# A two-layer decoder step on eight cores: instructions reordered in three stages, a third bank and a seventh gather buffer for the decode caches

## What was changed

GpSimd makes only two small constants ahead of the entry of layer 0; the other tables are set and loaded behind the entry's roots, and TensorE waits for them ahead of phase C. In phase A ScalarE's square of tile t + 5 and VectorE's scaling of tile t + 4 are emitted earlier in the step, and groups of the block before come ahead of the norm. In phase C the gated output of the step before comes ahead of the window branch, and the row sums stay behind it. In decode the transposes go round three PSUM banks, which moves small results from bank 6 to bank 7; a seventh buffer takes the gather of sample 5, seven gathers and two windows are emitted in the attention, VectorE's decode setup goes behind the first copies, and the eight weight pieces are emitted together ahead of the loop over pairs.

```diff
 def pool_setup(e, P):
     e.memset(P.onesb[:], 1.0).then_inc(q.s, q.up())
     e.memset(P.nhalf[:], -0.5).then_inc(q.s, q.up())
+    e.wait_ge(q.s, q.k)
+
+def pool_tables(e, P):          # called behind pool_enter of layer 0
...
-        e.dma_start(out=P.VCX[0:127, g, 65:97], in_=D['c_ov_p']).then_inc(c.s, c.dma())
-    e.wait_ge(c.s, c.k)
+        e.dma_start(out=P.VCX[0:127, g, 65:97], in_=D['c_ov_p']).then_inc(c.s, c.dma('tables'))
@@ act_phase_a
         act_a_ht(e, P, l, t + 4)
+        if t > 0:
+            act_a_square(e, P, l, t + 5)
         if tt == 1 and b > 0:
             act_a_norm(e, P, l, b - 1)
...
-        act_a_square(e, P, l, t + 5)
@@ dve_phase_a
+        dve_a_h(e, P, l, t + 4)
         e.wait_ge(P.act_a.s, P.act_a.at((l, 'hsq', t)))
         e.tensor_reduce(P.SS[t % 2], ...)
-        dve_a_h(e, P, l, t + 4)
...
+        early = [it for it in a_items(t) if it[0] < b]
+        for it in early:
+            dve_a_group(e, P, l, it)
         dve_a_norm(e, P, l, t)
         for it in a_items(t):
-            if it[1] != 'sq':
+            if it[1] != 'sq' and it not in early:
                 dve_a_group(e, P, l, it)
@@ dve_phase_c
         dve_c_compressed(e, P, l, qt + 1)
+        if qt > 0:
+            dve_c_output(e, P, l, qt - 1)
         if 0 <= qt < NT:
             dve_c_branch(e, P, l, qt, 2, 'w', 6)
         if qt > 0:
-            dve_c_output(e, P, l, qt - 1)
+            dve_c_rows_sum(e, P, l, qt - 1)
@@ pool_sample_rows
-    for n in range(3):
-        pool_gather(e, P, l, 0, n)
...
-    for n in range(3, 5):
+    for n in range(ROW_ONCE):       # ROW_ONCE = 5
         pool_gather(e, P, l, 0, n)
...
+    e.wait_ge(P.dve_s.s, P.dve_s.at((l, 'mix')))
+    e.wait_ge(q.s, q.k)
+    for G in range(2):
+        pool_window(e, P, l, G)
+    pool_gather(e, P, l, 0, ROW_ONCE)
+    e.wait_ge(P.pe_c2.s, P.pe_c2.at((l, 'sc', NT - 1, 'w', 1, NT - 1)))
+    pool_gather(e, P, l, 0, ROW_ONCE + 1)
@@ pool_gathers
-    pool_gather(e, P, l, 0, 5)
-    for G in range(2):
-        pool_window(e, P, l, G)
-    for n in range(6, N):
+    for n in range(7, N):
         pool_gather(e, P, l, 0, n)
     for u in range(4):
         pool_gather(e, P, l, 1, u)
+    if l + 1 < DEPTH:
+        e.wait_ge(P.pe_q.s, P.pe_q.at((l, 'u', NG - 1)))
+        for kc in range(5):
+            pool_w_in(e, P, l + 1, kc)
+        e.wait_ge(P.pe_q.s, P.pe_q.at((l, 'pv', NG - 1)))
+        for kc in range(5, 8):
+            pool_w_in(e, P, l + 1, kc)
     for u in range(NU):
...
         if u + 4 < NU:
             pool_gather(e, P, l, 1, u + 4)
-        if l + 1 < DEPTH:
-            pool_w_in(e, P, l + 1, u)
@@ pe_q_transposes (and the copies of it on ScalarE and VectorE)
+Q_BANK = (0, 1, 6)
+def q_bank(n, j):
+    return Q_BANK[(4 * n + j) % 3]
-        ps = bfv(P.PS[j % 2])
+        ps = bfv(P.PS[q_bank(n, j)])
```

More of the change, by code:

```diff
@@ L258, in pool_setup @@
     q = P.pool_setup
-    D = P.D
     e.memset(P.onesb[:], 1.0).then_inc(q.s, q.up())
     e.memset(P.nhalf[:], -0.5).then_inc(q.s, q.up())
+    e.wait_ge(q.s, q.k)
+def pool_tables(e, P):
+    q = P.pool_setup
+    D = P.D
+    c = P.cast_const
     e.memset(P.KA[:], 0.0).then_inc(q.s, q.up())
@@ L264, in pool_setup @@
     e.memset(P.VCX[:], 1.0).then_inc(q.s, q.up())
-    c = P.cast_const
     e.dma_start(out=P.TRI4[:], in_=D['c_tri4']).then_inc(c.s, c.dma())
@@ L899, in act_phase_a @@
             act_s0(e, P, l)
-        act_a_square(e, P, l, t + 5)
-        if t == 0:
+            act_a_square(e, P, l, t + 5)
             e.wait_ge(P.dve_a.s, P.dve_a.at((l, 'half')))
@@ L1689, in pe_phase_c @@
 def pe_phase_c(e, P, l):
+    if l == 0:
+        e.wait_ge(P.cast_const.s, P.cast_const.at('tables'))
     done = 0
@@ L1818, in dve_c_output, with dve_c_rows_sum @@
     e.tensor_tensor(P.MIXt[pb][:, 4:8, :], po, P.SZCt[pb], ALU.mult).then_inc(d.s, d.up((l, 'o', qt)))
-    XT = P.XTc[pb]
+def dve_c_rows_sum(e, P, l, qt):
+    d = P.dve_c2
+    XT = P.XTc[qt % 2]
     for nb in range(2):
@@ L1870, with ac_turn, ac_index @@
 NAC = 6
+ROW_ONCE = 5
+def ac_turn(br, n):
+    return N - 1 + n if br == 1 else n if n < ROW_ONCE else n - 1
+def ac_index(br, n):
+    return NAC if br == 0 and n == ROW_ONCE else ac_turn(br, n) % NAC
 def pool_gather(e, P, l, br, n):
-    i = br * N + n
-    g = P.gather[i % NAC]
+    i = ac_index(br, n)
+    g = P.gather[i]
     src = P.D['cache_cmp'] if br == 0 else P.D['cache_slc']
[L1877 to L1880, removed]
+    before = ac_turn(br, n) - NAC
+    if i < NAC and before >= N - 1:
+        e.wait_ge(P.pe_k.s, P.pe_k.at((l, 'pv', before - N + 1)))
+    elif i < NAC and before >= 0:
+        e.wait_ge(P.pe_q.s, P.pe_q.at((l, 'xt', before if before < ROW_ONCE else before + 1, 3)))
     if br == 0:
@@ L1885, in pool_gather @@
         at = P.PLACE[:, n:n + 1]
-    e.indirect_dma_start(out=P.AC[i % NAC], out_offset=None, in_=src[:, :],
+    e.indirect_dma_start(out=P.AC[i], out_offset=None, in_=src[:, :],
                          in_offset=bass.IndirectOffsetOnAxis(ap=at, axis=0)).then_inc(g.s, g.dma((l, br, n)))
@@ L1907, in pool_gathers @@
         e.wait_ge(P.pe_k.s, P.pe_k.at((l, 'xt', u)))
-        ac = P.AC[(N + u) % NAC].rearrange("p (r x) -> p r x", r=16)
+        ac = P.AC[ac_index(1, u)].rearrange("p (r x) -> p r x", r=16)
         e.memset(ac[:, :, 127:128], 1.0).then_inc(q.s, q.up((l, 'one', u)))
@@ L1917, in pool_gathers @@
             pool_gather(e, P, l, 1, u + 4)
-        if l + 1 < DEPTH:
-            pool_w_in(e, P, l + 1, u)
+Q_BANK = (0, 1, 6)
+def q_bank(n, j):
+    return Q_BANK[(4 * n + j) % 3]
 def pe_q_transposes(e, P, l, n):
     p = P.pe_q
-    s = n % 4
-    e.wait_ge(P.gather[n % NAC].s, P.gather[n % NAC].at((l, 0, n)))
+    k = ac_index(0, n)
+    e.wait_ge(P.gather[k].s, P.gather[k].at((l, 0, n)))
     for j in range(4):
         kv, hf = divmod(j, 2)
-        if j >= 2 or n > 0:
-            m, jj = (n, j - 2) if j >= 2 else (n - 1, j + 2)
-            if j % 2 == 0:
+        if 4 * n + j >= 3:
+            m, jj = divmod(4 * n + j - 3, 4)
+            if jj % 2 == 0:
                 e.wait_ge(P.act_q.s, P.act_q.at((l, 'xt', m, jj)))
@@ L1936, in pe_q_transposes @@
                 e.wait_ge(P.dve_q.s, P.dve_q.at((l, 'xt', m, jj)))
-        ps = bfv(P.PS[j % 2])
+        ps = bfv(P.PS[q_bank(n, j)])
         for rr in range(8):
             c0 = (hf * 8 + rr) * 256 + kv * 128
-            i = e.transpose(ps[:, rr * 128:(rr + 1) * 128], P.AC[n % NAC][:, c0:c0 + 128], P.identb[:])
+            i = e.transpose(ps[:, rr * 128:(rr + 1) * 128], P.AC[k][:, c0:c0 + 128], P.identb[:])
         i.then_inc(p.s, p.up((l, 'xt', n, j)))
@@ L1976, in pe_q_attend @@
     e.wait_ge(P.dve_q.s, P.dve_q.at((l, 'kc', G)))
+    if G == 2:
+        e.wait_ge(P.dve_t.s, P.dve_t.at((l, 'place', 0)))
     for s in range(4):
-        i = e.matmul(PS[6][0:127, s * 8:(s + 1) * 8], P.KC2s[:, s * 127:(s + 1) * 127], P.QTZ[:, 4 * G + s, :], start=True, stop=True)
+        i = e.matmul(PS[7][0:127, 128 + s * 8:136 + s * 8], P.KC2s[:, s * 127:(s + 1) * 127], P.QTZ[:, 4 * G + s, :], start=True, stop=True)
     i.then_inc(p.s, p.up((l, 'sc', G)))
@@ L2024, in act_q_exp @@
     e.wait_ge(P.pe_q.s, P.pe_q.at((l, 'sc', G)))
-    e.activation(P.PTs[0:127, :], P.PS[6][0:127, 0:32], AF.Exp, scale=0.125).then_inc(a.s, a.up((l, 'exp', G)))
+    e.activation(P.PTs[0:127, :], P.PS[7][0:127, 128:160], AF.Exp, scale=0.125).then_inc(a.s, a.up((l, 'exp', G)))
 def act_sample_cmp(e, P, l):
@@ L2034, in act_sample_cmp @@
                 e.wait_ge(P.pe_q.s, P.pe_q.at((l, 'xt', n, j)))
-                e.copy(P.XT4[:, j // 2, 0:8, s, :], bfv(P.PS[0])[:, 0:1024].rearrange("p (r c) -> p r c", r=8)).then_inc(a.s, a.up((l, 'xt', n, j)))
+                e.copy(P.XT4[:, j // 2, 0:8, s, :], bfv(P.PS[q_bank(n, j)])[:, 0:1024].rearrange("p (r c) -> p r c", r=8)).then_inc(a.s, a.up((l, 'xt', n, j)))
             if s == 1 and G > 0:
@@ L2067, in dve_sample_cmp @@
                 e.wait_ge(P.pe_q.s, P.pe_q.at((l, 'xt', n, j)))
-                e.tensor_copy(P.XT4[:, j // 2, 8:16, s, :], bfv(P.PS[1])[:, 0:1024].rearrange("p (r c) -> p r c", r=8)).then_inc(d.s, d.up((l, 'xt', n, j)))
+                e.tensor_copy(P.XT4[:, j // 2, 8:16, s, :], bfv(P.PS[q_bank(n, j)])[:, 0:1024].rearrange("p (r c) -> p r c", r=8)).then_inc(d.s, d.up((l, 'xt', n, j)))
+            if s == 1 and G == 0:
+                dve_sample_setup(e, P, l)
             if s == 0 and G == 3:
@@ L2090, in pe_t_rows @@
     e.wait_ge(P.dve_t.s, P.dve_t.at((l, 'ot', h)))
-    e.transpose(P.PS[6][:, 160:258], P.OT[0:98, :], P.identf[0:98, 0:98]).then_inc(p.s, p.up((l, 'ocn', h)))
+    e.transpose(P.PS[7][:, 160:258], P.OT[0:98, :], P.identf[0:98, 0:98]).then_inc(p.s, p.up((l, 'ocn', h)))
 def pe_t_shares(e, P, l, h):
@@ L2096, in pe_t_shares @@
     e.wait_ge(P.dve_t.s, P.dve_t.at((l, 'impn', h)))
-    e.matmul(P.PS[6][0:32, 272:305], P.GRP[:, :], P.IMPN[:, :], start=True, stop=True).then_inc(p.s, p.up((l, 'imp', h)))
```

(25 more changed lines are left out.)

## The computation

```python
DEPTH, BATCH, SEQ, DEC_BATCH, PAST_LEN, D_MODEL = 2, 8, 2048, 128, 2048, 1024
for l in range(DEPTH):
    # prompt: h = rmsnorm(x) ; one product with w_in gives all the inputs of the mixers
    glu, z_a, b_in, z_b, q, rows, gates, z_c = mixer_inputs(xp, pos_p, w_norm[l], w_in[l], g_q[l], g_k[l])
    y_a, cv = conv_mixer(glu, ...)        # depthwise conv 31, layer norm, silu, @ w_pw
    y_b, pl = pool_mixer(b_in, ...)       # trailing means 2/4/8/16, grouped @ w_pool
    o_c, o_s = sparse_branches(q, ...)    # compressed blocks (MLP) + top-8 blocks of 64
    o_w = window_attn_banded(q, ...)      # window 256
    xp = mixer_output(...)                # x + [y_a silu(z_a), y_b silu(z_b), o silu(z_c)] @ w_out
    # samples: the same for one token each
    past_c = cache_cmp_kv[l][page_table]  # whole paged cache, compressed by the MLP
    past_s = cache_slc_kv[l][page_table]  # only the top-8 blocks are used
    ...
    xs = mixer_output(...)
```

## The kernel as it stood

| | |
|---|---|
| time, median of 3 runs | 1977.8 us |
| the profiled execution's own time | 1966.31 us |
| its span (slowest core, core 2) | 1964.5 us (cores 1937.4 to 1964.5) |
| TensorE matmul busy | 1426.0 us (73%) |
| ScalarE / VectorE / GpSimd busy | 845.4 / 783.4 / 509.4 us |
| entry of layer 0, to the first projection | 0 to 75 us |
| phase A, layer 0 / layer 1 | about 85 to 412 / 1053 to 1385 us |
| phase C, layer 0 / layer 1 | about 476 to 806 / 1468 to 1768 us |
| decode, layer 0 / layer 1 | about 806 to 1015 / 1768 to 1964 us |
| moved by DMA | 183.03 MB, mean 93 GB/s |

### Its profile

How to read it: one execution, slowest core, us unless ns; L and a number is a source line. 1 busy time by engine, 2 the same in 40 slices (tenths; PEclk the granted TensorE clock), 3 DMA queues, 4 the chain that set the end, 5 groups by cost and what they waited for, 6 DMA issues and landing times.

```text
span 1964.5 us, 36809 instructions; the slowest of 8 cores (1937.4 to 1964.5 us)
## 1 busy us (share of the span) xinstructions
PE 1426.0 (73%) x11582; PEld 786.6 (40%) x11728; DVE 783.4 (40%) x2189; ACT 845.4 (43%) x1564; POOL 509.4 (26%) x577
## 2 busy tenths in 40 slices
PE   0468787785778888666646787797767788886776
PEld 0234343342334444454523343343323444445554
DVE  0244342436545443233223443334465554423332
ACT  0243332223457778333324432322235577764333
POOL 3246455642000000110202555646330000002010
PEclk9989898996899999877658898999868999998777
DMA  9312710258423221594871134112683232119655
GB/s 169 92 41 63 157 58 20 57 117 163 111 65 102 66 67 63 97 178 81 143 138 60 55 71 136 52 38 60 146 159 96 67 102 66 60 39 157 118 105 91
DMA packets 122289, 183.03 MB, mean 93 GB/s; under 512 B 47472, under 2 KB 97578, under 8 KB 115674
## 3 DMA queue, kind: packets, MB, share of 16 engines
q0 software_dynamic: 24128, 75.58, 23.0%
q1 hardware_dynamic: 97978, 105.10, 18.6%
HBM read 216.76 MB, written 49.22 MB: 135 GB/s over the span
## 4 chain that ended last, share of the span: by engine, by line
PE 45%; DVE 15%; issue 12%; POOL 9%; ACT 8%; DMA 7%; SPq 2%; DVEq 1%; ACTq 0%; POOLq 0%
PE ps L692 7%; PE ps L1645 7%; PE ps L704 4%; PE ps L773 4%; PE ps L1684 4%; PE ps L1959 3%; DMA KT<-cache_slc,arena 3%; PE ps L1940 3%; PE ps L1656 3%; ACT arena L2035 2%; POOL arena L927 2%; ACT arena L1724 2%; DMA VCX<-c_ov_p 2%; DVE arena L1044 1%; POOL arena L980 1%
## 5 line engine op out<-in xcount | busy, mean ns | idle before, releaser
L1724 ACT ACTIVATE arena<-ps 128x512 bf16<-128x512 f32 (+4 forms) x788 | 421.5, 601 | 193.5 <-PE ps L1684 127.4
L1684 PEld LDWEIGHTS ps<-VX,arena 128*128 128x128 bf16 x2896 | 160.6, 99 | 177.1 <-issue 133.5
L1684 PE MATMUL ps<-VX,arena 128*128 128x65 bf16 x2896 | 210.1, 196 | 19.3 <-ACT arena L1724 10.4
L1656 PE MATMUL ps<-arena,KA 128*128 128x512 bf16 x494 | 187.9, 387 | 42.5 <-DVE arena L1818 39.0
L692 PE MATMUL ps<-arena 128*128 128x512 bf16 x866 | 200.7, 386 | 6.5 <-DVE arena L1124 3.7
L1852 POOL MEMSET arena<- 128x1568 bf16 x2 | 2.8, 1409 | 619.1 <-SPq L243 619.1
L773 PE MATMUL ps<-arena 128*128 128x512 bf16 (+2 forms) x762 | 155.3, 361 | 4.0 <-ACTq L243 3.4
L1645 PE MATMUL ps<-arena 128*128 128x512 bf16 x494 | 136.8, 424 | 21.0 <-DVE arena L1818 9.2
L692 PEld LDWEIGHTS ps<-arena 128*128 128x128 bf16 x896 | 88.5, 100 | 108.9 <-issue 12.2
L1940 PE MATMUL ps<-identb,arena 128*128 128x128 bf16 x896 | 85.9, 270 | 56.3 <-ACT arena L2035 43.0
L704 PE MATMUL ps<-arena 128*128 128x512 bf16 x486 | 123.0, 413 | 0.7 <-issue 0.2
(11 more groups left out here) (358 smaller groups left out, 2392.6 us busy)
## 6 DMA issues: line engine op xcount, KB each, us to landing
arena<-w_in POOLq DMA_DIRECT2D x16, 774.0 KB, 33.1
stage<-xp SPq DMA_DIRECT2D x16, 512.0 KB, 4.5
arena<-qT_d SPq DMA_DIRECT2D x128, 64.0 KB, 3.2
arena<-xp SPq DMA_DIRECT2D x16, 512.0 KB, 4.5
x<-arena SPq DMA_DIRECT2D x16, 512.0 KB, 2.6
stage<-x SPq DMA_DIRECT2D x16, 512.0 KB, 4.3
arena<-x SPq DMA_DIRECT2D x16, 512.0 KB, 4.0
y_p<-arena SPq DMA_DIRECT2D x16, 512.0 KB, 2.6
```

The lines of the kernel that those rows point to most:

```text
L1656: i = e.matmul(b[:], P.KA[:, g, keys], P.QA[qt % 3][g].rearrange("p a b -> p (a b)"), start=True, stop=mask is None)
L1684: i = e.matmul(bank[:, h4 * 65:(h4 + 1) * 65], pt[:, h4 * 128:(h4 + 1) * 128], P.VX[:, kt, 1 if kind == 'w' else 0, g, :], start=first and ...
L1724: e.activation(P.PT[C_PT[u]][0:rows, :], P.PS[C_BANK[u]][0:rows, :], AF.Exp, scale=0.125).then_inc(a.s, a.up((l, 'exp') + u))
```

## On the chip

Run time went down by 6.6%.

The kernel takes 1845.13 us after the change (median of 4 runs, 1836.39 to 1855.4) against 1976.02 us before (median of 4). The ratio is 0.9344, with a 95% interval of 0.9294 to 0.9394: faster by 6.6%. The prediction was 1846 us.

What follows compares the result with a forecast made beforehand. The prediction took the kernel as bound by TensorE with holes, each a wait for one instruction in another engine's queue. Its terms, 18 + 60 + 24 + 30 = 132 us, taken from 1978 gave 1846 us, range 1800 to 1900.

Steps and rivals of the forecast that it cites:

- Start: Entry of layer 0: roots no longer wait for constant tables, weights alone hold the first projection, at 57 us; minus 18 us.
- Phase A: Phase A: 53.0 us of closing-product waits go nearly whole, 78.0 us for scaled rows by half; minus 60 us after root waits.
- Attention: Attention: waits of 39.0 + 9.2 us for the gated output shrink, the compressed branch still standing before it; minus 24 us.
- Decode: Decode: third bank hides most of 46.5 us waiting for ScalarE's copy, minus 25; earlier gathers and windows give perhaps 5.
- Weights of the second layer: First layer's last four selection gathers: eight weight pieces go ahead, but bytes in the queue are equal; no change in time.
- strongest way to the other side: Whole kernel: holes pass to the next wait, last gathers wait 37 us for weights, start's gain lost; 1975 us (within 2%: 0.05).

## Review

### Why the time was right and four of its terms were not

The main cause of the measured gain is the order of phase A: 91.6 of the 126 us that the stretches lost (median of the cores), and the same 91.4 us when that reordering alone was put into the kernel before. Of it, the closing groups ahead of the norm carry 59.9 us and the squares and scaled rows ahead of the sums 32.8 us, each measured by putting it back alone.

**Start: forecast -18 us, measured +1.2. This step failed.** It said that once the roots (the inverse square roots of the norms, made by GpSimd) no longer wait for the tables, the weights alone hold the projection back. The roots did come early, but the tables' memsets and loads had only moved to the other end of the same entry: TensorE waited 18.2 us for GpSimd at the barrier. With the memsets put into GpSimd's idle time and the loads behind the barrier the first projection came at 58.8 us instead of 76.3; the forecast had 57. The error was to follow the instruction that was freed and not the one that was moved.

**Phase A: forecast -60 us, measured -91.6. A term of the wrong size.** The forecast priced the two waits at 88 us and took 28 off for waits on GpSimd's roots that would come in their place. The waits behaved nearly as priced: 53.0 us of closing products fell to 4.5, and the scaled rows gave 39 us back, of which a new wait of 14.8 us for ScalarE took some. In all, TensorE's idle time in the two phases A of core 1 fell by 77 us, so about 11 of the 28 came back. The roots took next to none of it: VectorE waited for one ahead of a scaled row once in each layer, and TensorE 2.1 and 0.2 us behind it. And denser work ran at a higher granted clock: on core 1 it read 0.95 instead of 0.92 in phase A, and the same matmuls took 9 and 5 us less, which the forecast had not counted. With the closing groups alone put back, it read 0.92 and 0.91 again. The Trainium skill ("TensorE: Matmul & The Clock Gate", Part 1) says that the clock switches between 1.2 and 2.4 GHz by how busy the engine has been; by that rule a filled gap pays a second time, in shorter matmuls behind it, and these rows agree.

**Attention: forecast -24 us, measured -16.3. The mechanism was right and met a cost that the forecast left out.** The wait for the gated output went from 46.6 us on core 1 to 1.4. But the change also put five gathers in a row beside the attention, then two windows and a sixth. SyncE's store of a finished tile, which stands ahead of the next loads of queries, then landed in 11.2 to 13.9 us on every core instead of 2.6 to 5.5 us, the loads behind it were issued late, and TensorE waited 24.2 us for queries in the two layers (mean of the cores) instead of 2.2. With gathers and windows at their old places both attentions were shorter, by 7.9 and 7.3 us, 31.5 us under the kernel before; the wait for queries was 16.0 us, and why that much stayed is open. Of the 16.3 us, the 7.2 in layer 0 are no more than this stretch varies between kernels; the 9.1 in layer 1 are clear. The Trainium skill ("DMA: Bandwidth & Descriptors", Issuing engines are not separate DMA queues) says that transfers issued by different engines run on the same DMA engines and interleave; SyncE's store beside GpSimd's gathers, 13.9 us against 2.6 on core 1, agrees.

**Decode: forecast -25 us for the third bank and -5 for the prefetched gathers, measured -31.9.** With the gathers and windows put back to their old places, 25.7 us of it stayed and 6.2 us went, so both terms held in size. That the 25.7 us are the third bank's is argued and not shown by a run of its own: TensorE's wait for ScalarE's copy fell from 45.1 to 24.9 us on core 1, and stayed at 24.2 us without the prefetch. By the stretches the prefetch is a bad trade, 6 us here for 15 us in the attention, though the times of the whole kernel overlap (1821.92 to 1842.85 us without it, 1836.39 to 1853.18 us with it).

**Weights of the second layer: forecast 0, measured +12.9 us. This step failed.** It argued that the bytes in the queue are the same, so that the stage ends no later. But TensorE needs the selection gathers and not yet the weights, and eight pieces ahead of the fifth gather made it wait 27.9 us at once (core 1). With the pieces apart again the stretch took 102.9 us instead of 116.4, and the kernel 1825.01 to 1835.89 us. Equal bytes don't mean an equal end: the order decides what the engine that waits gets first.

The total was right by luck, since the errors cancel: 32 us too little for phase A against 19 too much for the start, 8 for the attention and 13 for the weights. It carries no evidence for the terms. The forecast's strongest way to the other side, 1975 us with the holes only passed on and a wait of 37 us for the second layer's weights, does not add up either: 1978 less 18 for the start and plus 37 is 1997 us.

### What to carry to other kernels

In an engine whose queue runs in order, look for each wait of the bottleneck at what stands in front of its releaser; a reordering that touches only slack on the other engines gave 91.6 of 126 us here without a single instruction less. Ask of each thing that is moved what waits at its new place: the tables went from the front of the entry to its barrier and nothing was gained, the gathers from the decode to the attention and, by the stretches, more was lost than gained. And in a queue of transfers put first what the bottleneck engine needs first, even where all of it has to be loaded in the end. A load that is fast by itself can still be late: look at what its issuing engine waits for ahead of it.

### What the runs showed of the hardware

GpSimd sat in the first barrier for 7.4 us after its last table load was issued, about the time that this load needed to land (7.1 us); the barrier begins with a drain of the engine. With the loads behind the barrier TensorE's wait there was 1.5 us. So a drain behind loads that GpSimd issued seems to last until they have landed; memsets and loads were moved together, and the drain by itself was not measured.

A store of 512 KB, issued by SyncE while five gathers of GpSimd were under way, landed in 11.2 to 13.9 us on all eight cores and in both layers. In the kernel before, the first stores of layer 0's attention landed in 2.6 to 5.5 us.

The mean granted clock on core 1 (it stands at 1.2 or 2.4 GHz, 0.5 or 1.0 in these traces) was 0.92 for phases A with 27 us of closing waits in 366 us, and 0.95 without them. The stretches grew by 59.9 us when waits of 48.5 us were put back.
